# Strassen's seven-product scheme in three of the eight k pairs of the first FFN's gate and up products

**Trace summary.** The page is one execution under the profiler, slowest core; times in us unless marked ns, Lnnn a source line. Parts: engine busy times, 40 slices in busy tenths (PEclk is TensorE's granted clock), DMA queues, the critical chain, the costliest instruction groups (busy, mean ns, idle before and its releaser), DMA issues.

```text
span 2507.2 us, 30891 instructions
## 1 busy us (share of the span) xinstructions
PE 2481.0 (99%) x11412; PEld 2059.2 (82%) x11412; DVE 1383.1 (55%) x1672; ACT 1236.9 (49%) x1558; POOL 47.8 (2%) x96
## 2 busy tenths in 40 slices
PE   8999999999999999999999999999999999999998
PEld 7888888888888888888888778878788888888887
DVE  5455554655554454554445587565665565555444
ACT  6446555445444444444445454564555554554443
POOL 1000100000000000000001000000000000000000
PEclk9999999999999999999999999999999999999999
DMA  7655555666666666666666545555656566566564
GB/s 222 193 176 158 176 152 160 201 192 203 191 189 189 189 183 195 189 190 189 190 192 196 156 144 160 159 177 191 185 174 194 176 193 190 170 200 202 194 192 160
DMA packets 239540, 459.46 MB, mean 183 GB/s; under 512 B 16614, under 2 KB 18832, under 8 KB 239072
## 3 DMA queue, kind: packets, MB, share of 16 engines
q1 hardware_dynamic: 237744, 452.65, 59.2%
q0 software_dynamic: 1680, 5.69, 0.7%
q10 hardware_dynamic: 32, 0.01, 0.0%
HBM read 456.19 MB, written 2.10 MB: 183 GB/s over the span
## 4 chain that ended last, share of the span: by engine, by line
PE 96%; DVE 2%; ACT 1%; issue 1%; DMA 0%; SPq 0%; DVEq 0%; ACTq 0%
PE acc L536 29%; PE acc L538 29%; PE acc L537 29%; PE acc L557 1%; PE acc L555 1%; PE acc L556 1%; PE mis L509 1%; PE mis L943 1%; DVE lo L1451 1%; PE mis L634 1%; PE mis L851 1%; PE mis L623 0%; ACT hi L981 0%; DMA raw<-in_w_in 0%; PE mis L655 0%
## 5 line engine op out<-in xcount | busy, mean ns | idle before, releaser
L1451 DVE TENSOR_TENSOR lo<-raw,hi 128x1024 fp32r<-128x1024 f32 x858 | 1040.2, 1222 | 910.8 <-ACT hi L981 908.7
L981 ACT ACTIVATE hi<-raw 128x1024 fp32r<-128x1024 f32 x858 | 895.4, 1056 | 825.1 <-PE acc L538 777.2
L536 PE MATMUL acc<-hi,xb_hi 128*128 128x512 f32 x1888 | 742.7, 393 | 4.3 <-DVE lo L1451 4.3
L538 PE MATMUL acc<-hi,xb_lo 128*128 128x512 f32 x1888 | 736.1, 390 | 0.0
L537 PE MATMUL acc<-lo,xb_hi 128*128 128x512 f32 x1888 | 735.4, 390 | 0.0
L536 PEld LDWEIGHTS acc<-hi,xb_hi 128*128 128x128 f32 x1888 | 354.9, 188 | 81.7 <-DVE lo L1451 9.4
L538 PEld LDWEIGHTS acc<-hi,xb_lo 128*128 128x128 f32 x1888 | 354.7, 188 | 74.7
L537 PEld LDWEIGHTS acc<-lo,xb_hi 128*128 128x128 f32 x1888 | 355.1, 188 | 72.1
L536 PE MATMUL acc<-hi,xa_hi 128*128 128x512 f32 (+1 forms) x704 | 275.0, 391 | 4.0 <-DVE lo L1451 2.4
L538 PE MATMUL acc<-hi,xa_lo 128*128 128x512 f32 (+1 forms) x704 | 271.7, 386 | 0.0
L537 PE MATMUL acc<-lo,xa_hi 128*128 128x512 f32 (+1 forms) x704 | 271.4, 386 | 0.0
(11 more groups left out here) (337 smaller groups left out, 1469.5 us busy)
## 6 DMA issues: line engine op xcount, KB each, us to landing
raw<-in_w_in SPq DMA_DIRECT2D x216, 512.0 KB, 4.0
raw<-in_w_ffn_in SPq DMA_DIRECT2D x176, 512.0 KB, 4.5
raw<-in_w_gate SPq DMA_DIRECT2D x88, 512.0 KB, 4.5
raw<-in_w_up SPq DMA_DIRECT2D x88, 512.0 KB, 4.4
raw<-in_w_down SPq DMA_DIRECT2D x88, 512.0 KB, 4.2
raw<-in_w_ffn_out SPq DMA_DIRECT2D x88, 512.0 KB, 4.2
raw<-in_w_out SPq DMA_DIRECT2D x32, 512.0 KB, 4.5
raw<-in_w_o SPq DMA_DIRECT2D x32, 512.0 KB, 4.3
```

What stands on the lines that cost most here:

```text
L536: nc.tensor.matmul(o, xh, wh, start=kb == 0, stop=False)
L538: last = nc.tensor.matmul(o, xl, wh, start=False, stop=kb == k - 1)
L981: nc.scalar.activation(hi[:, slot, :, 0:width], raw[:, slot, :, 0:width], ACT.Copy)\
L1451: V.tensor_tensor(lo[:, slot, :, 0:width], raw[:, slot, :, 0:width], hi[:, slot, :, 0:width].bitcast(F32), ALU.subtract).then_inc(lo_ready, 1)
```

**Starting point.**

| | before |
|---|---|
| median of 3 runs | 2509.62 us |
| lowest, highest | 2508.75, 2510.74 us |
| profiled execution, its own time | 2508.92 us |
| profiled execution, its span | 2507.2 us |
| TensorE busy | 2481.0 us (99%) |
| VectorE busy | 1383.1 us (55%) |
| ScalarE busy | 1236.9 us (49%) |
| chain that ended last | TensorE 96%, VectorE 2%, ScalarE 1% |
| moved by DMA | 459.46 MB, mean 183 GB/s |

**Computes.**

```python
hn = rmsnorm(h, ffn_norm[l])
h = h + (jax.nn.silu(hn @ w_gate[l]) * (hn @ w_up[l])) @ w_down[l]
```

**Modification.** The first of the 11 pairs keeps its old form. In each of the other ten, k pairs 0, 3 and 5 of eight (F_KIND) are computed by Strassen's scheme: the 2 x 2 x 2 block products of two k blocks, two token halves and the two tiles gate and up are formed by seven products instead of eight, 21 matmuls for 24. Sums of the weight blocks (T1, T2, T4, and T3 in place of a block) are made by VectorE in float32 and then split into hi and lo; the sums of activation blocks (`xf`) are made once, in the first pair. Gate and up chunks alternate. Raw, hi and lo buffers become six slots of two halves: a chunk lands in the lo half, hi is written to the other half, and lo overwrites the raw data. Four products collect in the four banks of `mis`, and VectorE combines them with `acc` at the end of a pair (`middle`, `middle_end`, `finish`). ScalarE copies the turned result to `ff_raw` and it is split during the first tile of the down product. Semaphore declarations, a few definitions and the first pair, whose code is unrolled, are left out here.

```diff
+F_KIND = "SPPSPSPP"
+F_S = (0, 3, 5)
+F_SLOT = (0, 1, 3, 5, 2, 4)
+F_FIRST = 1
+F_NEW = FT - F_FIRST
+F_PER = 2 * KD // CK
...
+        ff_raw = at("ff_raw", A0, [KF, T])
+        ff_lo = at("ff_in_place_lo", A0, [KF, T], F32R)
+        ff_hi = at("ff_top_hi", A0 + KF * T, [KF, T], F32R)
+        f0 = A0 + KF * T
+        xf = at("xf", f0, [3, 2, 4, P], F32R)
+        xf_raw = at("xf_raw", f0, [3, 2, 4, P])
+        tf = at("tf", f0 + 3072, [2, 2, 3, W], F32R)
+        tf_raw = at("tf_raw", f0 + 3072, [2, 2, 3, W])
+        dsum = at("dsum", f0 + 9216, [TT, W])
+        usum = at("usum", f0 + 10240, [TT, W])
+        wf = at("wf", R0, [6, 2, CK, W], F32R)
+        wf_raw = at("wf_raw", R0, [6, 2, CK, W])
...
-            couple("ffn", w_gate, w_up, 0, 0, KD, FT)
+            couple("ffn", w_gate, w_up, 0, 0, KD, F_FIRST)
+            def ffn_chunk(i, k, h):
+                c = f_chunk(i, k, h)
+                if c < 2:
+                    sp.wait_ge(lo_ready, F_OLD)
+                elif c < 4:
+                    sp.wait_ge(chunk_used, F_OLD - 2)
+                elif c < 6:
+                    sp.wait_ge(chunk_used, F_OLD)
+                else:
+                    sp.wait_ge(f_used, c - 6 + 1)
+                src = (w_gate, w_up)[h][:, CK * k:CK * k + CK, i * W:(i + 1) * W]
+                sp.dma_start(wf_raw[:, f_slot(c), 1, :, :], src).then_inc(f_in[f_slot(c)], 16)
+            for i in range(F_FIRST, FT):
+                for k in range(KD // CK):
+                    for h in range(2):
+                        ffn_chunk(i, k, h)
+            for c in range(RING):
+                sp.wait_ge(f_used, F_END - 2 if c < 2 else F_END - 3)
+                sp.dma_start(raw[:, (PH["down"][0] + c) % RING, :, :], w_down[:, CK * c:CK * c + CK, 0:W])\
+                    .then_inc(raw_in[(PH["down"][0] + c) % RING], 16)
             plain("down", w_down, 0, KF, 2)
...
-            couple("ffn", KD, xb, FT, lambda i: turn(i + (i2 - 1), stg, 0), sides=i1)
+            n0, t0, _, per = PH["ffn"]
+            tile(Count(n0), 0, KD, xb, tiles_of(t0), t0 % 2, sides=i1, hook={4: lambda: turn(i2 - 1, stg, 0)})
+            tile(Count(n0), per, KD, xb, tiles_of(t0 + 1), (t0 + 1) % 2)
+            bank_p1, bank_q7 = misf[0][:, 0:W], misf[0][:, W:2 * W]
+            bank_q5, bank_q6 = misf[1][:, 0:W], misf[1][:, W:2 * W]
+            c11, c21 = acc[par][:, 0, :], acc[par][:, 1, :]
+            c12, c22 = acc[1 - par][:, 0, :], acc[1 - par][:, 1, :]
...
+            def product(o, x, wh, wl, first, end):
+                nc.tensor.matmul(o, x[0], wh, start=first, stop=False)
+                nc.tensor.matmul(o, x[0], wl, start=False, stop=False)
+                return nc.tensor.matmul(o, x[1], wh, start=False, stop=end)
...
+            def strassen(i, k):
+                ca, cb, g = f_chunk(i, k, 0), f_chunk(i, k, 1), f_set(i, k)
+                first, end = k == F_S[0], k == F_S[-1]
+                sa, sb, st, q = f_slot(ca), f_slot(cb), g % 2, F_S.index(k)
+                b11, b21 = ([wf[:, sa, p, kk, :] for p in range(2)] for kk in range(2))
+                t3, b22 = ([wf[:, sb, p, kk, :] for p in range(2)] for kk in range(2))
+                t1, t2, t4 = ([tf[:, st, p, j, :] for p in range(2)] for j in range(3))
+                form = [[xf[:, q, p, j, :] for p in range(2)] for j in range(4)]
+                a11, a12, a22 = xp(2 * k, 0), xp(2 * k + 1, 0), xp(2 * k + 1, 1)
+                old = i - F_FIRST
+                pe.wait_ge(f_lo, ca + 1)
+                if first and old:
+                    pe.wait_ge(p1_out, old)
+                product(bank_p1, a11, *b11, first, end)
+                if not first:
+                    product(c11, a12, *b21, False, False).then_inc(f_used, 1)
+                pe.wait_ge(f_lo, cb + 1)
+                if i == F_FIRST:
+                    pe.wait_ge(xf_lo, q + 1)
+                if first and old:
+                    pe.wait_ge(x_ok, old)
+                last = product(bank_q7, form[FD], *t3, first, end)
+                if not first:
+                    last = product(c12, form[FG], *b22, False, False)
+                    last.then_inc(f_used, 1)
+                pe.wait_ge(t_lo, g + 1)
+                if first and old:
+                    pe.wait_ge(y_ok, old)
+                    pe.wait_ge(ff_out, old)
+                product(bank_q5, form[FE], *t1, first, end)
+                last = product(bank_q6, form[FF_], *t2, first, end)
+                if first:
+                    if old:
+                        pe.wait_ge(tile_sum, 4 * old)
+                    else:
+                        pe.wait_ge(acc_free[par], 2 * (t0 // 2 + 1))
+                    product(c11, a12, *b21, True, False).then_inc(f_used, 1)
+                    if not old:
+                        pe.wait_ge(acc_free[1 - par], 2 * ((t0 + 1) // 2 + 1))
+                    product(c12, form[FG], *b22, True, False).then_inc(f_used, 1)
+                product(c21, a22, *t4, first, False).then_inc(t_used, 1)
+            def plain_pair(i, k):
+                first, end = k == F_KIND.index("P"), k == KD // CK - 1
+                for h, (o0, o1) in enumerate(((c11, c21), (c12, c22))):
+                    c = f_chunk(i, k, h)
+                    pe.wait_ge(f_lo, c + 1)
+                    for kk in range(CK):
+                        w2 = [wf[:, f_slot(c), p, kk, :] for p in range(2)]
+                        product(o0, xp(2 * k + kk, 0), *w2, False, end and kk == 1)
+                        last = product(o1, xp(2 * k + kk, 1), *w2, first and h == 1 and kk == 0, end and kk == 1)
+                    last.then_inc(f_used, 1)
+            for i in range(F_FIRST, FT):
+                for k in range(KD // CK):
+                    if k == KD // CK - 1:
+                        pe.wait_ge(y_ok, i - F_FIRST + 1)
+                        turn(i2 + i - 1, stg, 1)
+                    if F_KIND[k] == "S":
+                        strassen(i, k)
+                    else:
+                        plain_pair(i, k)
             i3 = PH["down"][2]
-            plain("down", KF, ff, 2, sides=i2, item=i3 - 1)
+            pe.wait_ge(tile_sum, 4 * F_NEW)
+            pe.wait_ge(ff_out, F_NEW)
+            plain("down", KF, [ff_hi, ff_lo], 2, sides=i2, item=i3 - 1)
...
+                if i > F_FIRST:
+                    gates_on(i - 1)
+                f_hi_of(i, 2, 1)
+                f_hi_of(i, 3, 0)
+                f_hi_of(i, 3, 1)
+                f_hi_of(i, 4, 0)
+                t_hi_of(i, 3)
+                f_hi_of(i, 4, 1)
+                f_hi_of(i, 5, 0)
+                f_hi_of(i, 5, 1)
+                f_hi_of(i, 6, 0)
+                t_hi_of(i, 5)
+                for k, h in ((6, 1), (7, 0), (7, 1)):
+                    f_hi_of(i, k, h)
+                act.wait_ge(t_used, f_set(i, F_S[-1]) + 1)
+                if i > F_FIRST + 0:
+                    act.wait_ge(staged, stages(i2 + i - 1))
+                nc.scalar.activation(dsum[:, 0, :], misf[0][:, 0:W], ACT.Copy).then_inc(p1_out, 1)
+                if i < FT - 1:
+                    first_chunks(i + 1)
+                else:
+                    ff_split_hi(0)
+                    ff_split_hi(1)
+                ff_copy(i - 1)
+                if i < FT - 1:
+                    f_hi_of(i + 1, 1, 1)
+                    f_hi_of(i + 1, 2, 0)
             n0, t0, i3, per = PH["down"]
             for j in range(DT):
                 for c in range(per):
+                    if j == 0:
+                        if c < RING:
+                            act.wait_ge(f_used, F_END - (1 if c < 2 else 4))
+                        if c == LEAD:
+                            gates_on(FT - 1)
+                        if c % 2 == 0 and c // 2 + 2 < FT - 1:
+                            ff_split_hi(c // 2 + 2)
...
+            def sums(i, k):
+                ca, cb, g = f_chunk(i, k, 0), f_chunk(i, k, 1), f_set(i, k)
+                sa, sb, st = f_slot(ca), f_slot(cb), g % 2
+                dve.wait_ge(f_in[sa], 16 * (ca // 6 + 1))
+                dve.wait_ge(f_in[sb], 16 * (cb // 6 + 1))
+                if g >= 2:
+                    dve.wait_ge(t_used, g - 1)
+                b11, b21 = (wf_raw[:, sa, 1, kk, :] for kk in range(2))
+                b12, b22 = (wf_raw[:, sb, 1, kk, :] for kk in range(2))
+                f1, f2, f4 = (tf_raw[:, st, 1, j, :] for j in range(3))
+                V.tensor_tensor(f1, b11, b12, ALU.add).then_inc(t1_ok, 1)
+                V.tensor_tensor(b12, b12, b22, ALU.add).then_inc(t3_ok, 1)
+                yield
+                dve.wait_ge(t1_ok, g + 1)
+                V.tensor_tensor(f2, f1, b22, ALU.add).then_inc(t2_ok, 1)
+                dve.wait_ge(t2_ok, g + 1)
+                V.tensor_tensor(f4, f2, b21, ALU.add).then_inc(t4_ok, 1)
+                yield
+            def f_lo_of(i, k, h):
+                c = f_chunk(i, k, h)
+                dve.wait_ge(f_hi, c + 1)
```

(218 more changed lines are left out.)

5 lines of the change are left out of this document (3 added, 2 removed).

**Predicted.** TensorE was taken to bound the kernel, with a loop through VectorE holding each pair at 43.9 us: 2509.6 - 20.4 (matmuls) + 16.4 (waits) + 8 (seams) = 2513.6 us. Predicted 2513 us, range 2498 to 2526.

**After the run.** The kernel needs nearly the same time, 0.28% less.

| | before | after |
|---|---|---|
| median | 2509.62 us (9 runs) | 2502.17 us (9 runs) |
| lowest, highest | 2508.23, 2510.76 us | 2500.18, 2504.68 us |
| span of the profiled execution | 2507.2 us | 2500.1 us |
| TensorE busy, matmuls | 2481.0 us, 11412 | 2467.1 us, 11322 |
| VectorE busy | 1383.1 us | 1555.0 us |

The ratio is 0.9972 with a 95% interval of 0.9963 to 0.9980: the change makes the kernel 7.4 us faster. Ninety matmuls have gone. The next lines are from the page of the changed kernel: its busy line, VectorE's and the DMA's busy tenths in 40 slices, and the issues of the gate and up weights (size, median us from issue to landing).

What follows compares the result with a forecast made beforehand.

Steps and rivals of the forecast that it cites:

- the two ends: Seams where the ten changed pairs begin and end: about 3 us at the start, about 5 at the down product, 8 together.
- TensorE bounds the stretch: In the ten changed pairs, gapless matmuls set the time; nine fewer a pair remove 20.4 us, alone giving 42.3 us a pair.
- VectorE's chain: In each pair, chunk 9's use through reload, splits and sums to the same chunk: 43.9 us, giving 16.4 of 20.4 us back.
- handovers: Within the loop of each pair, a few passes of work between units, counted in its 43.9 us.
- TensorE's part: In the loop of each pair, TensorE's work from the accumulator's restart to the end of chunk 9: 23.1 us.
- the entry: Start of the changed stretch: sums and splits wait for the last old chunk, about 3 us.
- the exit: At the down product, TensorE waits for two chunk splits and four closing sums behind its last matmul: about 5 us.
- The prediction's other case: Changed pairs: faster landings or overlapping VectorE operations bring the loop to TensorE's 42.3 us, 2497 us; faster by over 0.2%: 0.30.

**Why the prediction was wrong.**

The main cause of the measured 7.4 us: TensorE's matmuls set the time of the FFN stretch before and after, ten pairs each need nine fewer of them and became 1.87 us shorter (18.7 us), and about 11 us of that were lost at the two ends of the stretch. With the nine matmuls a pair alone put back the period returned from 42.56 to 44.43 us, that of before, and the time went to 2519.9 us, 10 us over the kernel before. The prediction had the sign of the result wrong, 4 us slower for 7.4 us faster; that 2502.2 us lies inside its range comes from the width of the range.

- The prediction said that TensorE bounds the stretch and that 90 matmuls at 0.227 us, 20.4 us, leave it: right in mechanism and nearly in size. 18.7 us arrive. The missing 0.17 us a pair is mostly a small delay, 0.13 us, at the restart of the first accumulator. The four closing sums can only start when the pair's last matmul is through; they begin 0.2 us after TensorE has gone on to the next pair and take 2.5 us, and TensorE has just 12 matmuls, 2.72 us, of other work in the meantime. With one product more there, in the kernel with the matmuls put back, the delay is gone.
- **It said that VectorE's chain takes 43.9 us a pair and so gives 16.4 of the 20.4 us back: this is the step that failed.** The prediction followed one chain round: a chunk is used, its slot is loaded again, the chunk is split, the banks are combined, the next pair's sums and splits are made, the accumulators are closed, and TensorE goes on to the same chunk. The chain exists: two more VectorE operations in it (1.2 us) lengthened each pair by 0.66 us and the kernel by 5.1 us, while the same two at another place cost nothing. But it is shorter than TensorE's 42.55 us: by estimate 42.0 us, the 43.22 us of the lengthened kernel less the 1.2 us put in, or 42.35 us, the changed kernel's own round less the 0.2 us that VectorE waits in it. A chain that is shorter than the bound costs nothing. Being sized 1.6 to 1.9 us too long, 4% of it, made the difference between hardly any gain a pair and nearly the full one. With the scheme in two of the eight k pairs only, which leaves the work in the chain as it is, the kernel took 2509.5 to 2510.7 us: the time followed the matmuls.
- Where 1.55 us of it lay, by one round of the changed kernel (a load issued at 854.81 us, its first split at 858.60): a chunk landed in 3.8 us and not in 4.5, for a reason that no run isolates; VectorE needed 14.0 us from the last chunk's split to the last closing sum and not 14.7; the 0.5 us set aside for handovers was hardly needed; TensorE's part was 0.35 us longer than thought. VectorE's operations had been taken at their mean durations or near them. One that needs nothing from the one ahead starts 0.60 us after it (512 columns) or about 1.14 (1024 columns). The timeline of the changed kernel, from the last chunk's split to the closing sums, shows the starts:

```profile
859.69 1.23 DVE L2051 TENSOR_TENSOR wf<-wf_raw,wf 128x1024 fp32r<-128x1024 f32 x1 [1.00 <-ACT wf L1389]
860.84 0.68 DVE L2073 TENSOR_TENSOR usum<-mis,dsum 128x512 f32<-128x512 f32 x1
861.55 0.69 DVE L2075 TENSOR_TENSOR dsum<-mis,usum 128x512 f32<-128x512 f32 x1
862.16 0.68 DVE L2076 TENSOR_TENSOR usum<-mis,usum 128x512 f32<-128x512 f32 x1
862.76 0.68 DVE L2038 TENSOR_TENSOR tf_raw<-wf_raw 128x512 f32<-128x512 f32 x1
863.36 0.68 DVE L2039 TENSOR_TENSOR wf_raw<-wf_raw 128x512 f32<-128x512 f32 x1
863.96 0.68 DVE L2080 TENSOR_TENSOR usum<-mis,dsum 128x512 f32<-128x512 f32 x1
864.56 0.68 DVE L2042 TENSOR_TENSOR tf_raw<-tf_raw,wf_raw 128x512 f32<-128x512 f32 x1
865.28 0.69 DVE L2044 TENSOR_TENSOR tf_raw<-tf_raw,wf_raw 128x512 f32<-128x512 f32 x1
866.00 3.50 DVE L2051 TENSOR_TENSOR wf<-wf_raw,wf 128x1024 fp32r<-128x1024 f32 x3
869.41 1.75 DVE L2058 TENSOR_TENSOR tf<-tf_raw,tf 128x1536 fp32r<-128x1536 f32 x1
871.37 0.69 DVE L2087 TENSOR_TENSOR dsum<-acc,dsum 128x512 f32<-128x512 f32 x1 [0.20 <-PE acc L884]
871.97 0.68 DVE L2088 TENSOR_TENSOR dsum<-acc,dsum 128x512 f32<-128x512 f32 x1
872.57 1.28 DVE L2090 TENSOR_TENSOR usum<-acc,usum 128x512 f32<-128x512 f32 x2
```

  A step of 0.60 (862.16 to 862.76) is an operation that needs nothing of its predecessor, one of 0.72 (864.56 to 865.28) one that does. The closing sums wait 0.20 us for TensorE here, which is the sign that VectorE is ahead and not behind. The kernel before had shown this already, with two operations that took 1.41 us together where each lasts 0.747 us (columns of the line: us in total, mean ns, wait before):

```profile
L1748 DVE SCALAR_TENSOR_TENSOR stg<-acc,small,stg 128x512 f32<-128x512 f32 x20 | 14.1, 747 | 4.0 <-PE acc L538 4.0
```
- It said that the entry costs about 3 us: right, 2.7 us.
- It said that the exit costs about 5 us: too low. It is 6.55 us, since a split of the FFN's result, 1.14 us, also stands behind TensorE's last matmul, and 1.8 us more for nine matmuls at or near the half clock, which the prediction didn't have. With the closing sums of one accumulator put first, and the other's left for later, the wait fell to 2.7 us and the kernel to 2496.6 us.
- The prediction's other case named what happened: faster landings and overlapping VectorE operations let the chain fall to TensorE's pace, 2497 us. It got the two ends too low by 3 us (8 for 11.05) and the gain a pair too high by 0.17 us; with the measured terms it is 2509.6 - 18.7 + 0.2 (two longer periods) + 11.05 = 2502.15 us.

**What to carry to other kernels.**

When two limits lie within a few per cent of each other, price the longer chain from start-to-start distances in a timeline and not from mean durations, and give the outcome in which the chain just fits a chance of its own: below the bound it costs nothing, above it the whole difference, every time round. When a repeated body gets a new form, add up what stands behind the last instruction of the bounding engine at both of its ends: here 11 of the 18.7 us gained went there, and reordering the end alone gave 4 us of them back.

**What the runs showed of the hardware.**

- TensorE ran slowly behind gaps that are short. Behind the 6.55 us without matmuls ahead of the down product the granted clock was 0.50 of full, that is 1.2 instead of 2.4 GHz, for the first 3.4 us of matmuls, which cost 1.8 us; the five other kernels with this gap lost 1.8 to 2.7 us there. Behind 2.7 us, with the end reordered, it was 0.50 for 3.4 us too, beginning 0.7 us after the matmuls had begun again, and cost 1.7 us. A gap of 2.2 us in the second block stands in the profiles of all eight kernels: the clock fell to 0.50 behind it for 3.4 us in two of them (the kernel before, at 1425 us, and the changed kernel, at 1418 us) and stayed full in six. Gaps under 1 us at the entry, at 655 to 660 us, were not followed by it. The slow matmuls start 0.427 us apart. The Trainium skill, "TensorE: Matmul & The Clock Gate", section "Wait — 56ns, not 53.3ns?", gives 426.7 ns for 512 columns at the lower clock, and the trace agrees; at the full clock it gives 215.7 ns, and the trace has 227 ns for these fp32r matmuls, each with its own weight load, so the measured figure is the one used here.
- An engine at 88% busy (VectorE, 37.6 of 42.6 us) cost the bounding engine nothing a pair beyond the 0.17 us of the restart (in seven of nine pairs), with six buffers and a fixed order of work.
